# Decoder layer on eight cores: the first four v heads go through half of the tokens at a time, with a fourth slab buffer and sixteen places for mixed tiles

### What is the reference?

```python
p = x @ w_in                      # 2048 -> 9 * 2048 columns: ua va za xb cb bb zb ga gb
# mixer A: 8 heads of 256 columns, chunks of 128 tokens, W_s lower-triangular
v  = layer_norm(gelu(va), ln_g, ln_b)          # per head, over its 256 columns
ya = gelu(ua) * (einsum('hts,bcshd->bcthd', W_s, v) + b_s) * silu(za)
yb = bb * (causal_conv3(cb * xb) + conv_b) * silu(zb)
out = (sigmoid(ga) * (ya @ w_oa) + sigmoid(gb) * (yb @ w_ob)) @ w_out
x   = layer_norm(alpha * x + out)
```

### Which lines change?

The groups run in another order: pairs 0 and 1 (heads 0 to 3) through the first 1,024 tokens, then both through the second; pairs 2 and 3 as before. Slabs 2 and 3 are queued ahead of the second half of `x`, slab 3 into a fourth buffer that lies in a part of the second half's Strassen operands, which are written later. Mixed tiles go to sixteen places in place of three: tiles 0 to 31 to eight others in the same region, tiles 32 to 51 to the three of before, the last twelve to eight places (three old, five in space that the stage has by then done with).

```diff
+V_GROUPS = [(pair, tp, t) for tp in range(2) for pair in range(2) for t in range(2)]
+V_GROUPS += [(pair, tp, t) for pair in range(2, 4) for tp in range(2) for t in range(2)]
-def v_head(g, hh): return 2 * (g // 4) + hh
+def v_head(g, hh): return 2 * V_GROUPS[g][0] + hh
-def v_done(h): return 8 * (4 * (h // 2) + 3) + (8 if h % 2 else 4)
+def v_done(h): return 8 * V_GROUPS.index((h // 2, 1, 1)) + (8 if h % 2 else 4)
+def raw_slot(w): return w if w <= 3 else (w - 1) % 3
+def raw_turn(w): return 0 if w <= 3 else (w - 1) // 3
+def raw_before(w): return w - 4 if w < 7 else w - 3
+MX_SLOT = [8 + n % 8 for n in range(32)] + [(n - 32) % 3 for n in range(32, 52)]
+MX_SLOT += [3, 4, 5, 2, 0, 1, 6, 7, 2, 0, 1, 6]
+MX_TURN = [MX_SLOT[:n].count(MX_SLOT[n]) for n in range(64)]
+MX_ALL = [MX_SLOT.count(i) for i in range(16)]
-    RAW = [view(RAW_O + i * 8192, 8192, BF16) for i in range(3)]
+    RAW = [view(o, 8192, BF16) for o in (RAW_O, RAW_O + 8192, RAW_O + 16384, XB + 4 * 8192)]
     MX = [view(T_O + 30720 + i * 2048, 2048, F32) for i in range(3)]
+    MX += [view(R2_O + 10240 + i * 2048, 2048, F32) for i in range(3)]
+    MX += [view(R2_O + 28672 + i * 2048, 2048, F32) for i in range(2)]
+    MX += [view(XB + 5 * 8192 + i * 2048, 2048, F32) for i in range(8)]
...
         def v_group(g):
-            tp, t = divmod(g % 4, 2)
+            pair, tp, t = V_GROUPS[g]
...
-                if g < 4 and hh == 0 and c % 2 == 0:
-                    e.wait_ge(s_x[2 * g + c // 2], 32)
+                if pair == 0 and hh == 0 and c % 2 == 0:
+                    e.wait_ge(s_x[4 * tp + 2 * t + c // 2], 32)
...
                 e.wait_ge(s_mp, n + 1)
-                if n >= 3:
-                    e.wait_ge(s_mxs[n % 3], 16 * (n // 3))
-                e.scalar_tensor_tensor(out=MX[n % 3].rearrange("p (c t) -> p c t", c=4),
+                if MX_TURN[n] > 0:
+                    e.wait_ge(s_mxs[MX_SLOT[n]], 16 * MX_TURN[n])
+                e.scalar_tensor_tensor(out=MX[MX_SLOT[n]].rearrange("p (c t) -> p c t", c=4),
...
         load_x(0, 1, 0)
         load_x(0, 1, 1)
+        load_slab(2)
+        load_slab(3)
         load_x(1, 0, 0)
         load_x(1, 0, 1)
         load_x(1, 1, 0)
         load_x(1, 1, 1)
-        load_slab(2)
...
-            for w in range(3, NV + 2):
-                if (v_done(w - 3) - 1) // 8 == g:
-                    e.wait_ge(s_v, v_done(w - 3))
+            for w in range(4, NV + 2):
+                if (v_done(raw_before(w)) - 1) // 8 == g:
+                    e.wait_ge(s_v, v_done(raw_before(w)))
                     load_slab(w)
```

More of the change, by code:

```diff
@@ L82, with mx_tiles @@
 V_ITEMS = [[(0, 0), (0, 1), (1, 0), (1, 1), (0, 2), (0, 3), (1, 2), (1, 3)]] + [[divmod(i, 4) for i in range(8)]] * 15
-def v_head(g, hh): return 2 * (g // 4) + hh
-def v_done(h): return 8 * (4 * (h // 2) + 3) + (8 if h % 2 else 4)
-def mx_tiles(h, tp): return [4 * (4 * (h // 2) + 2 * tp + t) + 2 * (h % 2) + dh for t in range(2) for dh in range(2)]
+V_GROUPS = [(pair, tp, t) for tp in range(2) for pair in range(2) for t in range(2)]
[5 more added lines that the diff above has]
+def raw_before(w): return w - 4 if w < 7 else w - 3
+def mx_tiles(h, tp): return [4 * V_GROUPS.index((h // 2, tp, t)) + 2 * (h % 2) + dh for t in range(2) for dh in range(2)]
+MX_SLOT = [8 + n % 8 for n in range(32)] + [(n - 32) % 3 for n in range(32, 52)]
+MX_SLOT += [3, 4, 5, 2, 0, 1, 6, 7, 2, 0, 1, 6]
+MX_TURN = [MX_SLOT[:n].count(MX_SLOT[n]) for n in range(64)]
+MX_ALL = [MX_SLOT.count(i) for i in range(16)]
 LOAD_AT = {w: LAST_Q[w - 3] + 1 if w - 3 >= NV else 0 for w in range(NV + 2, NSLAB)}
@@ L193, in build_program @@
     MGS = [view(s * XB + 32768, 16384, BF16, "p (k t) -> p k t", k=KC) for s in range(2)]
-    XY = [view(RAW_O + i * 8192, 8192, F32) for i in (2, 0, 3, 1, 4, 5)]
+    XY = [view(RAW_O + i * 8192, 8192, F32) for i in (1, 2, 3, 0, 4, 5)]
     LNG = view(T_O, 8192, F32)
@@ L230, in bank, with plain, plainf @@
     def bank(q, k): return (b22, b21, b12, b11)[k](q)
-    def plain(w, i, j): return RAW[w % 3].rearrange("p (j i k c) -> p j i k c", j=2, i=2, k=8)[:, j, i]
-    def plainf(w, i, j): return RAW[w % 3].rearrange("p (j i f) -> p j i f", j=2, i=2)[:, j, i]
+    def plain(w, i, j): return RAW[raw_slot(w)].rearrange("p (j i k c) -> p j i k c", j=2, i=2, k=8)[:, j, i]
+    def plainf(w, i, j): return RAW[raw_slot(w)].rearrange("p (j i f) -> p j i f", j=2, i=2)[:, j, i]
     s_wc = nc.alloc_semaphore("s_wc")
@@ L245, in build_program @@
     s_x = [nc.alloc_semaphore("s_x%d" % i) for i in range(8)]
-    s_raw = [nc.alloc_semaphore("s_raw%d" % i) for i in range(3)]
+    s_raw = [nc.alloc_semaphore("s_raw%d" % i) for i in range(4)]
     s_v = nc.alloc_semaphore("s_v")
@@ L252, in build_program @@
     s_mx = nc.alloc_semaphore("s_mx")
-    s_mxs = [nc.alloc_semaphore("s_mxs%d" % i) for i in range(3)]
+    s_mxs = [nc.alloc_semaphore("s_mxs%d" % i) for i in range(16)]
     s_xs = nc.alloc_semaphore("s_xs")
@@ L305, in raw @@
         def raw(w):
-            e.wait_ge(s_raw[w % 3], 16 * (w // 3 + 1))
+            e.wait_ge(s_raw[raw_slot(w)], 16 * (raw_turn(w) + 1))
         def product(out, lhs, rhs, more=False):
@@ L318, in v_group @@
                 h = v_head(g, hh)
-                wv = RAW[h % 3].rearrange("p (k c) -> p k c", k=KC)
+                wv = RAW[raw_slot(h)].rearrange("p (k c) -> p k c", k=KC)
                 if c == 0:
                     raw(h)
-                if g < 4 and hh == 0 and c % 2 == 0:
-                    e.wait_ge(s_x[2 * g + c // 2], 32)
+                if pair == 0 and hh == 0 and c % 2 == 0:
+                    e.wait_ge(s_x[4 * tp + 2 * t + c // 2], 32)
                 if n >= 4:
@@ L490, in run_act @@
                         for i in range(3):
-                            e.wait_ge(s_mxs[i], 16 * len(range(i, 64, 3)))
+                            e.wait_ge(s_mxs[i], 16 * MX_ALL[i])
                     e.activation(out=SZ[k % 2], in_=bank(q, k), func=AF.Silu).then_inc(s_con, 1)
@@ L567, in xsum @@
                 e.wait_ge(s_x[tp * 4 + t], 32)
+            if tp == 1 and b >= 5:
+                for m in range(8 + 4 * (b - 5), 12 + 4 * (b - 5)):
+                    e.wait_ge(s_mxs[m], 16 * MX_ALL[m])
             e.tensor_tensor(out=XRF[tp][b], in0=xplain(tp, *i), in1=xplain(tp, *j), op=op).then_inc(s_xs, 1)
@@ L580, in wsum @@
                 e.wait_ge(s_v, 128)
+                for m in range(3, 6):
+                    e.wait_ge(s_mxs[m], 16 * MX_ALL[m])
             elif w == W_OWN:
@@ L969, in load_slab @@
             src = w_v_d[w] if w < NV else w_q_d[w - NV] if w < NV + 64 else wo_s[(w - NV - 64) % 16]
-            e.dma_start(out=RAW[w % 3], in_=src).then_inc(s_raw[w % 3], 16)
+            e.dma_start(out=RAW[raw_slot(w)], in_=src).then_inc(s_raw[raw_slot(w)], 16)
         def load_x(tp, j, half):
@@ L1061, in store_mx @@
         def store_mx(g):
-            tp, t = divmod(g % 4, 2)
+            tp, t = V_GROUPS[g][1:]
             for i in range(4):
@@ L1065, in store_mx @@
                 e.wait_ge(s_mx, n + 1)
-                e.dma_start(out=mx_d[y_uz(v_head(g, i // 2), tp)][:, 2 * (i % 2) + t, :], in_=MX[n % 3]).then_inc(s_mxs[n % 3], 16)
+                e.dma_start(out=mx_d[y_uz(v_head(g, i // 2), tp)][:, 2 * (i % 2) + t, :], in_=MX[MX_SLOT[n]]).then_inc(s_mxs[MX_SLOT[n]], 16)
         def load_mx(n):
@@ L1070, in load_mx @@
             for i in mx_tiles(h, tp):
-                e.wait_ge(s_mxs[i % 3], 16 * (i // 3 + 1))
+                e.wait_ge(s_mxs[MX_SLOT[i]], 16 * (MX_TURN[i] + 1))
             if n > 0:
```

### What does the profiler show before the change?

One profiled execution on the slowest core, in us unless ns is written; L12 is line 12 of the kernel. 1 busy time (PEld: TensorE's weight loads), 2 busy tenths in 40 slices (PEclk: granted clock), 3 DMA queues, 4 the chain that ended last, 5 costly groups with the idle time before them and its releaser, 6 DMA issues.

```text
span 2469.0 us, 38429 instructions; the slowest of 8 cores (2456.2 to 2469.0 us)
## 1 busy us (share of the span) xinstructions
PE 2418.8 (98%) x12804; PEld 1208.3 (49%) x12804; DVE 1674.4 (68%) x2720; ACT 500.2 (20%) x777; POOL 342.8 (14%) x313
## 2 busy tenths in 40 slices
PE   5999999999999999999999999999999999999998
PEld 4899644444444444444444444444444444444443
DVE  2677766666676877767768774444448888884866
ACT  1122133333322121121121222222220000000211
POOL 2111122222100000000000000000002233221432
PEclk9999999999999999999999999999999999999999
DMA  9865644544545556455552335454567489659562
GB/s 159 144 109 105 137 107 128 124 112 108 123 85 104 106 93 117 81 116 96 102 111 48 65 77 137 120 139 120 152 236 241 171 279 302 221 187 315 197 230 94
DMA packets 87742, 351.74 MB, mean 142 GB/s; under 512 B 7296, under 2 KB 40192, under 8 KB 58624
## 3 DMA queue, kind: packets, MB, share of 16 engines
q0 software_dynamic: 19920, 151.01, 31.8%
q1 hardware_dynamic: 58640, 189.35, 23.2%
q10 hardware_dynamic: 8992, 8.92, 1.0%
HBM read 360.79 MB, written 122.68 MB: 196 GB/s over the span
## 4 chain that ended last, share of the span: by engine, by line
PE 93%; DMA 5%; DVE 1%; issue 0%; POOL 0%; SPq 0%; DVEq 0%; ACT 0%; ACTq 0%; POOLq 0%
PE ps L311 76%; PE ps L438 9%; PE ps L328 7%; DMA mx_s<-arena 2%; DMA arena<-g_s 1%; DMA arena<-xT 1%; PE ps L349 1%; PE ps L342 0%; DVE arena L700 0%; DVE arena L635 0%; DVE arena L585 0%; POOL arena L1044 0%; DVE arena L661 0%; SPq L1095 0%; DVE arena L948 0%
## 5 line engine op out<-in xcount | busy, mean ns | idle before, releaser
L311 PE MATMUL ps<-arena 128*128 128x512 bf16 x8960 | 1940.2, 379 | 9.8 <-DVE arena L635 4.7
L311 PEld LDWEIGHTS ps<-arena 128*128 128x128 bf16 x8960 | 875.4, 98 | 1066.3 <-issue 16.7
L585 DVE TENSOR_TENSOR arena<-arena 128x1024 bf16<-128x1024 bf16 x480 | 335.5, 741 | 3.3 <-DMA arena<-wo_s 3.3
L328 PE MATMUL ps<-arena 128*128 128x256 bf16 x2048 | 232.3, 276 | 26.7 <-DMA arena<-xT 24.8
L328 PEld LDWEIGHTS ps<-arena 128*128 128x128 bf16 x2048 | 202.4, 99 | 53.6 <-issue 27.8
L438 PE MATMUL ps<-arena 128*128 128x512 bf16 x1024 | 221.2, 379 | 0.0
L448 ACT ACTIVATE arena<-ps 128x512 f32<-128x512 f32 x160 | 95.5, 597 | 587.9 <-PE ps L311 575.4
L597 DVE TENSOR_TENSOR arena<-ps,arena 128x512 f32<-128x512 f32 x160 | 109.5, 684 | 128.1 <-PE ps L311 128.0
L970 POOL DMA_DIRECT2D arena<-w_q x64 | 34.8, 544 | 1146.7 <-PE ps L311 1135.3
L602 DVE TENSOR_TENSOR arena<-arena,ps 128x512 f32<-128x512 f32 x160 | 109.9, 687 | 98.7 <-PE ps L311 87.1
L607 DVE TENSOR_TENSOR ps<-arena,ps 128x512 f32<-128x512 f32 x160 | 111.3, 696 | 87.4 <-PE ps L311 81.6
(11 more groups left out here) (63 smaller groups left out, 1014.5 us busy)
## 6 DMA issues: line engine op xcount, KB each, us to landing
arena<-w_q POOLq DMA_DIRECT2D x64, 1024.0 KB, 10.9
arena<-wo_s POOLq DMA_DIRECT2D x32, 1024.0 KB, 9.0
g_s<-arena SPq DMA_DIRECT2D x29, 1024.0 KB, 4.4
arena<-g_s SPq DMA_DIRECT2D x58, 512.0 KB, 9.4
y_s<-arena SPq DMA_DIRECT2D x32, 768.0 KB, 5.9
arena<-y_s SPq DMA_DIRECT2D x24, 1024.0 KB, 13.3
mx_s<-arena SPq DMA_DIRECT2D x64, 256.0 KB, 4.8
arena<-mx_s SPq DMA_DIRECT2D x16, 1024.0 KB, 6.8
```

The source lines that it names most:

```text
L311: m = e.matmul(out, lhs[:, k], rhs[:, k], start=(k == 0 and not more), stop=(k == 7), skip_group_check=more)
L328: m = e.matmul(ps[:, n % 4, 0:256], xk[:, c // 2, k // 2, (c % 2) * 128:(c % 2 + 1) * 128], wv[:, k, :], start=(k == 0), stop=(k == KC - 1))
L585: e.tensor_tensor(out=SUMF[sums_of(w)][:, k], in0=plainf(w, ai, aj), in1=plainf(w, bi, bj), op=op).then_inc(s_ws, 1)
```

### How long did it take before?

| | before |
|---|---|
| three runs, us | 2473.23, 2473.49, 2469.26 (median 2473.23) |
| profiled execution, us | 2470.56 |
| its span, slowest core (5) | 2469.0 |
| spans of the cores | 2456.2 (core 2) to 2469.0 |
| granted TensorE clock | 0.995 (core 5) to 0.997 |
| TensorE busy | 2418.8 us (98%) |
| VectorE busy | 1674.4 us (68%) |
| ScalarE / GpSimd busy | 500.2 / 342.8 us |

### What did the forecast say?

TensorE, busy for 98% of the span, was taken to bound the kernel. Winning 6.7 us near 107 us and 5.4 us near 290 us, together 12 us, gave 2473 - 12 = 2461 us, between 2455 and 2469.

### Did it help?

The edit hardly moved the run time (-0.33%).

The kernel takes 2464.5 us (median) against 2473.1 us, a ratio of 0.9967 with a 95% interval of 0.9959 to 0.9976: about 8 us or 0.33% faster. (A few executions of each kernel, in which one die ran slow, are left out of every ratio.) The forecast was 2461 us, between 2455 and 2469.

What follows compares the result with a forecast made beforehand.

Steps and rivals of the forecast that it cites:

- The other two have one root: v stage: TensorE's waits near 107 us (2.8) and 290 us (4.7) both come from VectorE idling 41.0 us for stores.
- with time to spare: v stage: slabs 2 and 3 ahead of x's second half give the next groups their data in time; no size given.
- The two stalls, near 107 and near 290 us: Slowest core, v stage: first costs 3.4 us plus 3.3 us slow clock, 6.7 won; second 8.1 us, 5.4 won.
- the third that was held back: Stall near 290 us: only two thirds of 8.1 us counted, as the last two tiles reuse a crowded store's place.
- The sum of 12 us: Slowest core: 6.7 us near 107 us plus 5.4 us near 290 us, taken off 2473 us.
- first wait: Start of the kernel: TensorE waits 24.8 us for the first pieces of x; the change leaves this alone.
- The rival: v stage: unblocked tile stores slow loads, slabs 2 and 3 come late; about 2475 us; slower by over 0.2%: chance 0.04.

### Why was the prediction right, and where its terms were off?

**The main cause is the stalls of TensorE in the first 290 us, and they went as forecast.** VectorE had three places for evicted tiles and stood idle 41.0 us on the slowest core until stores had landed. With sixteen places and the new order it waits 6.1 us on that core, the pauses of 2.8 us near 107 us and 4.7 us near 290 us shrink to none and 1.3 us, and the clock, granted at half for parts of 10 us behind each, stays at full. By VectorE's first step on the eighth Strassen product, a mark that both traces share, the slowest core was 9.8 us earlier and the mean core (the mean over the eight cores) 7.3 us; in three traces with the old stage and four with the new one it is 10.3 us on the core that comes last and 7.0 us on the mean core.

**The metric gained more than the mean core, since it follows the worst core.** Over repeated runs (14 of the kernel before, 8 of the full change, not taken side by side) the mean core went from 2464.9 to 2459.4 us, 5.5 us, and the slowest from 2471.2 to 2462.5 us, 8.7 us (a copy of the change with other slab addresses, run beside those 14: 2459.1 and 2462.2 us); the distance between the first and the last core fell from 13.6 to 6.7 us. In the `v` stage the stalls hit the cores unequally (before, core 2 had none near 107 us; only cores 1 and 5 had one of 4 us or more near 290 us), so that taking them away is worth most on the core that sets the time.

**"The other two have one root", the stores: half wrong.** With the sixteen places alone, in the old order of groups and loads, the kernel had a ratio of 0.998, with the order and the fourth slab buffer alone 0.9981, with both 0.9967. The places alone still leave a wait of up to 3.3 us for the fourth slab near 100 us, which the old order asks for just after a buffer for it comes free. The order alone takes away the pause near 107 us although VectorE still idles 40.0 us for stores, but leaves smaller waits near 91 us, and it leaves the whole 4.8 us near 290 us. From the first mixing to the first step of the first Strassen product the mean core took 219.0 to 221.5 us in three traces of the old stage, 217.7 with the places alone, 218.5 with the order alone and 215.2 to 215.3 with both. The prediction gave the order no term of its own, only that its data come "with time to spare".

**The two stalls, near 107 and near 290 us: sized rightly for core 5, the second by luck.** On that core the stretch from the first mixing to the first Strassen product fell from 222.7 to 215.2 us, 7.5 us where the prediction had 6.7. From there to the eighth product it fell from 105.4 to 99.8 us, 5.6 us where it had 5.4. But the 5.4 was two thirds of a stall put at 8.1 us (4.7 us of pause and 3.4 us of slow clock), and the stall cost only 6.9 us (105.4 less the 98.5 us that the stretch takes without a pause, which is 99.8 less 1.3): 1.1 of the 3.4 us was slow clock in 5 us in which TensorE was busy for 0.50 us, and so was counted once as pause and again as clock. And 1.3 us of pause are left, not the third that was held back. One error offset the other. The 1.3 us are the same on all cores and have another cause: VectorE finishes the first Strassen product (on core 5 until 281.2 us) before it evicts the first of the last four tiles (until 281.8 us).

**The sum of 12 us: too large, by the step that carried one core's stalls over to the slowest of eight.** The old slowest core did win more than 12 us: it reached the eighth product at 373.5 instead of 388.6 us, 15.1 us, of which 7.5 and 5.6 us are the two stalls and 2.0 us a luckier first wait. On the mean core the two stalls were worth 5.9 and 1.7 us. Another core is slowest now, core 7. Beside what core 5 did before, its first mixing began 2.2 us later (62.7 against 60.5 us), since its second wait for `x` lasted 7.2 us and not 4.9; it won 7.5 and 4.6 us by the stalls that it did not have, and took 5.1 us longer over six products late in the kernel, of which the next paragraph tells. That is 4.8 us less in sum; the two profiled spans differ by 4.4 us. The first wait varies from core to core and from run to run (23.9 to 26.1 us for `x` in all over the eight cores after the change), and nothing in the change touches it.

**A term that was missing: some of the gain is given back where the DMA queues are full.** In the output projection each core reloads `y`, gates and slabs between about 2,000 and 2,080 us, with the DMA engines busy nearly the whole time. From the 144th to the 150th Strassen product (`quad`) the mean core took 74.3 and 74.6 us in two traces with the old `v` stage, and 77.3, 77.6 and 78.6 us in three with the new one. In the first profiled pair 2.5 us of the difference is TensorE standing idle longer (3.5 us before, 6.0 after), and most of the rest the slow clock behind that, which came on seven of eight cores after the change and on none before. Core 2 shows the giving back whole: it reached quad 8 2.9 us earlier and ended 0.9 us later (2457.1 against 2456.2 us). Put at a quarter of their size, the twelve loads of `y` there bring both kernels to 72 us (71.9 and 72.2), so the extra time hangs on these loads and the queues that they fill. The slabs' new addresses are not its cause: put back, they left 77.3 us. How much of the metric this costs stays open: the traces show 3 to 4 us, but the two kernels with quarter loads differ by 7.4 us in repeated runs, no more than the 8.2 us of the two with whole loads. In those runs the quarter loads won about as much in the kernel before (ratio 0.9982) as in the full change (0.9952 against 0.9967).

*Why* the queues are slower after the change is open as well. The traces agree with cores that get into each other's way. At quad 144 the cores of a pair (0 and 1, 2 and 3, and so on) stood 6.0 us apart in the kernel before and 2.9 us after; over the seven traces with whole loads there, the pair distances of 6.8, 6.0, 3.9, 3.8, 3.0, 3.0 and 2.9 us went with six quads of 74.6, 74.3, 76.0, 76.8, 77.6, 77.3 and 78.6 us. That is a correlation; no run moved the cores apart on purpose. The Trainium skill, HBM Reference, Specifications (TRN2), says that the two cores of a domain share its bandwidth and gives about 358 GB/s per core when both stream. This case's trace agrees that there is a limit of this kind: with whole loads core 5 moved 305 to 334 GB/s wherever its DMA engines were busy at 0.97 to 1.01 of the time, from 2,000 to 2,080 us before and to 2,060 us after the change (quarter loads: 176 to 250 GB/s at 0.47 to 0.85). That the pair's sharing is what sets this limit, no run here shows.

**The rival did not come.** Earlier tile stores were to make slabs 2 and 3 late for the third group; after the change TensorE waits on no core between 60 and 125 us.

The likeliest time was 3.5 us too low, inside the range, and the side of the change was right. As far as the traces go, about half of the 3.5 us was lost in the stage itself, where the last core won 10.3 and not 12 us, and the rest behind it.

### What carries over to other kernels?

Where eight cores run one program and the slowest counts, size a stall on several cores: taking away one that hits them unequally is worth more than its mean, but the end then belongs to whichever core is unlucky in a wait that the change leaves. When two parts of a change seem to cure the same stall, ask of each which stall shows up if it is left out. And when the clock is slow behind a pause, count only the part in which the engine works: the part inside the pause is in the pause already. Look ahead, too, for stretches with full DMA queues: time won before them is not sure to reach the end.

### What did the runs show of the hardware that was not expected?

How long the slow clock lasts behind the first wait depends on more than the pause. After a pause of 4.9 us that ended at 35.6 us, core 5 of the kernel before had:

```profile
30.00:35.00 5.00, 0.67 (x7) 0.36 (x4) 0.79 (x3) 0.39 (x1) 1.09 (x1) 0.83 1.07 236
35.00:40.00 5.00, 4.39 (x21) 3.08 (x22) 0.24 (x1) 0.38 (x1) 0.00 (x0) 0.50 1.03 153
40.00:45.00 5.00, 5.00 (x46) 4.45 (x44) 1.59 (x6) 0.77 (x2) 0.00 (x0) 0.98 1.03 169
```

After a pause of 7.2 us that ended at 37.4 us, core 7 of the full change:

```profile
30.00:35.00 5.00, 0.18 (x2) 0.00 (x0) 0.61 (x2) 0.39 (x1) 0.67 (x1) 0.76 0.97 162
35.00:40.00 5.00, 2.63 (x13) 1.87 (x14) 0.00 (x0) 0.00 (x0) 0.00 (x0) 0.50 1.05 170
40.00:45.00 5.00, 5.00 (x35) 3.85 (x34) 1.22 (x4) 0.77 (x2) 0.00 (x0) 0.71 1.03 169
```

The clock is slow partly inside the pause, where it costs nothing, so the loss is better read from the work behind the pause. At the full clock the matmuls between its end and the first mixing take 22.7 us (7.0 + 1.7 + 14.0, from stretches of these traces). The rows below are the first matmuls behind the pause on cores 5, 0 and 7 of the full change and, on the line after each, the first mixing:

```profile
34.39 8.55 PE L350 MATMUL ps<-arena 128*128 128x256 bf16 x64 [5.06 <-DMA arena<-xT]
58.46 1.06 PE L364 MATMUL ps<-arena 128*128 128x128 bf16 x16
33.88 9.87 PE L350 MATMUL ps<-arena 128*128 128x256 bf16 x64 [4.90 <-DMA arena<-xT]
59.27 1.06 PE L364 MATMUL ps<-arena 128*128 128x128 bf16 x16
37.37 9.82 PE L350 MATMUL ps<-arena 128*128 128x256 bf16 x64 [7.19 <-DMA arena<-xT]
62.71 1.06 PE L364 MATMUL ps<-arena 128*128 128x128 bf16 x16
```

So a pause of 5.1 us was followed by 24.1 us, one of 4.9 us by 25.4 us and one of 7.2 us by 25.3 us: 1.4, 2.7 and 2.6 us lost to the clock. On core 5 of the kernel before, 4.9 us of pause were followed by 24.9 us, 2.2 us lost. The longer pause cost no more than a shorter one, and two of nearly the same length differed by a factor of two. The Trainium skill, TensorE: Matmul & The Clock Gate, What's actually happening, has the gate fall to half when TensorE has been idle and rise again when it has been busy for a while; the traces agree in the two levels (0.50 and 1.00 granted) and in the fall during a pause.
